# Own rows' queries and gates in a hybrid decoder step: weights stationary instead of moving

**Profile.** One profiled execution on the slowest core, in us unless ns is written; L12 is line 12 of the kernel. 1 busy time (PEld: TensorE's weight loads), 2 busy tenths in 40 slices (PEclk: granted clock), 3 DMA queues, 4 the chain that ended last, 5 costly groups with the idle time before them and its releaser, 6 DMA issues.

```text
span 944.9 us, 13620 instructions; the slowest of 8 cores (939.2 to 944.9 us)
## 1 busy us (share of the span) xinstructions
PE 909.6 (96%) x5533; PEld 689.3 (73%) x5533; DVE 601.6 (64%) x640; ACT 547.8 (58%) x708; POOL 82.2 (9%) x132
## 2 busy tenths in 40 slices
PE   4899999999999999999999999999999999999986
PEld 4778988999889988888879756556666666666543
DVE  5885653443333343345252479999998898897886
ACT  5756643433323333334242479998888887877764
POOL 0000000000101100100101001121100101002011
PEclk9999999999999999999999999999999999999998
DMA  8699967479985246365566799999999999999992
GB/s 262 222 272 249 239 184 217 152 222 243 202 254 166 94 162 239 108 228 171 178 210 201 246 322 346 343 310 343 344 343 323 344 342 342 332 337 346 338 337 87
DMA packets 34227, 240.90 MB, mean 255 GB/s; under 512 B 5048, under 2 KB 5208, under 8 KB 8232
## 3 DMA queue, kind: packets, MB, share of 16 engines
q1 hardware_dynamic: 30692, 227.81, 76.5%
q0 software_dynamic: 3472, 12.21, 4.0%
HBM read 237.63 MB, written 19.12 MB: 272 GB/s over the span
## 4 chain that ended last, share of the span: by engine, by line
PE 78%; DMA 10%; DVE 6%; ACT 3%; issue 1%; SPq 1%; ACTq 0%; DVEq 0%
PE unit_a L514 5%; PE unit_b L514 5%; PE unit_a L515 5%; PE unit_a L516 5%; PE unit_b L515 5%; PE unit_b L516 5%; DMA w_raw<-in_w_up 4%; DMA w_raw<-in_w_down 4%; DVE w_low L1327 3%; PE unit_a L493 3%; PE unit_b L493 3%; PE unit_b L494 3%; PE unit_a L494 3%; PE unit_a L495 3%; PE unit_b L495 3%; DMA w_raw<-in_w_own 2%
## 5 line engine op out<-in xcount | busy, mean ns | idle before, releaser
L1327 DVE TENSOR_TENSOR w_low<-w_raw,w_high 128x1024 fp32r<-128x1024 f32 (+1 forms) x286 | 448.1, 1607 | 72.2 <-ACT w_high L981 71.7
L981 ACT ACTIVATE w_high<-w_raw 128x1024 fp32r<-128x1024 f32 (+1 forms) x286 | 378.2, 1363 | 188.1 <-PE unit_b L516 127.3
L514 PE MATMUL unit_a<-x_parts,w_high 128*128 128x260 f32 x400 | 115.4, 288 | 2.8 <-DVE w_low L1327 2.8
L514 PE MATMUL unit_b<-x_parts,w_high 128*128 128x258 f32 x400 | 115.3, 288 | 0.0
L515 PE MATMUL unit_a<-x_parts,w_high 128*128 128x260 f32 x400 | 114.3, 286 | 0.0
L516 PE MATMUL unit_a<-x_parts,w_low 128*128 128x260 f32 x400 | 113.7, 284 | 0.0
L515 PE MATMUL unit_b<-x_parts,w_high 128*128 128x258 f32 x400 | 113.5, 284 | 0.0
L516 PE MATMUL unit_b<-x_parts,w_low 128*128 128x258 f32 x400 | 112.2, 281 | 0.0
L1346 DVE TENSOR_TENSOR unit<-unit_b,inv_rms 128x258 f32<-128x258 f32 x27 | 11.5, 427 | 156.5 <-PE unit_b L516 156.4
L514 PEld LDWEIGHTS unit_a<-x_parts,w_high 128*128 128x128 f32 x400 | 76.4, 191 | 7.7 <-issue 6.4
L514 PEld LDWEIGHTS unit_b<-x_parts,w_high 128*128 128x128 f32 x400 | 75.2, 188 | 1.8 <-issue 1.6
(11 more groups left out here) (356 smaller groups left out, 1429.8 us busy)
## 6 DMA issues: line engine op xcount, KB each, us to landing
w_raw<-in_w_up SPq DMA_DIRECT2D x88, 1024.0 KB, 16.1
w_raw<-in_w_down SPq DMA_DIRECT2D x44, 1024.0 KB, 27.8
w_raw<-in_w_units SPq DMA_DIRECT2D x27, 1024.0 KB, 9.0
w_raw<-in_w_own SPq DMA_DIRECT2D x20, 1024.0 KB, 7.7
w_raw<-in_w_out SPq DMA_DIRECT2D x12, 1024.0 KB, 6.1
out_k_moved<-in_cache_k SPq DMA_DIRECT2D x14, 584.0 KB, 11.3
out_v_moved<-in_cache_v SPq DMA_DIRECT2D x14, 584.0 KB, 13.8
w_raw<-in_w_out_late SPq DMA_DIRECT2D x4, 1024.0 KB, 6.3
```

Source lines behind the costliest of these rows:

```text
L514: pe.matmul(out, WH[s][:, w], XH[:, k, t], start=k == 0, stop=False)
L981: act.activation(WH[part][:, n], RAW[slot][:, n], ACT.Copy).then_inc(hi_done, 2 // len(pieces(c)))
L1327: dve.tensor_tensor(WL[part][:, n], RAW[slot][:, n], WH[part][:, n].bitcast(F32), ALU.subtract).then_inc(lo_done, 2 // len(pieces(c)))
```

**Old kernel.**

| what | before |
|---|---|
| median of 3 runs | 946.27 us (944.68 to 946.65) |
| the profiled execution: its time, and its span on the slowest core | 946.67 us, 944.9 us |
| TensorE busy with matmuls, whole span | 909.6 us (96%) |
| VectorE, ScalarE busy, whole span | 601.6 us (64%), 547.8 us (58%) |
| chain that ended last, by engine | PE 78%, DMA 10%, DVE 6%, ACT 3% |
| 100 to 140 us: PE busy, DMA share | 39.65 of 40 us, 0.80 |
| 220 to 260 us: PE busy, DMA share | 39.65 of 40 us, 0.97 |
| 650 to 900 us (FFN): PE busy, DMA share | 248.35 of 250 us, 1.00 |

**Computes.**

```python
xn = rms_norm(x, g_attn_norm)
proj = xn @ w_in                       # D = 2048 in, float32
qa, ka, va, ga, za, qb, kb, vb = jnp.split(proj, ...)
log_a = jax.nn.log_sigmoid((za @ w_gate_up + b_gate).astype(F32)) / GLA_TAU
...
q_dec = qc * jnp.exp(cum)              # qc from qa, scaled by dk ** -0.5
...
o_a = rms_norm(o_a, g_gla_norm.reshape(GLA_HEADS, GLA_DV)).reshape(b, t, GLA_V_W)
o_a = (o_a * jax.nn.silu(ga.astype(F32))).astype(x.dtype)
```

**Patch.** Own chunks now keep 128 x 128 blocks of the weights stationary. For each of the 16 contraction tiles, four blocks f of 128 features are taken; the high weights are passed by both parts of x in one matmul of 140 columns (70 high, 70 low), the low weights by the 70 high columns. A group now fills both `own` banks, features on the partitions, with the two parts side by side; VectorE adds them and multiplies by the inverse RMS. The transposes of the window queries are gone, and the GLA queries and gates are used with features on the partitions. Beside this, a chunk of the first 12 units reports when its first half is done (`half_done`), and ScalarE starts on the first half of a later chunk that takes the same buffers at that point.

```diff
         def own(g, kc):
             c = OWN_C[g][kc]
-            if kc == 0 and g >= 2:
-                pe.wait_ge(own_read, g - 1)
-            panel(c, OB[g % 2][0:NT, :], lambda k: XH[:, k, 0:NT], lambda k: XL[:, k, 0:NT], kc)
+            if kc == 0 and g:
+                pe.wait_ge(own_read, 2 * g)
+            s = PARTS[c][0]
+            for j in range(KC):
+                if j % 2 == 0:
+                    pe.wait_ge(lo_done, 2 * c + 1 + j // 2)
+                k = KC * kc + j
+                for f in range(4):
+                    w = slice(j * N + f * P, j * N + (f + 1) * P)
+                    out = OB[f // 2][:, f % 2 * 2 * NT:(f % 2 + 1) * 2 * NT].rearrange("p (i t) -> p i t", i=2)
+                    pe.matmul(out, WH[s][:, w], X2[:, k, :, 0:NT], start=k == 0 and f % 2 == 0, stop=k == KT - 1, skip_group_check=True)
+                    ins = pe.matmul(out[:, 0, :], WL[s][:, w], XH[:, k, 0:NT], start=False, stop=k == KT - 1, skip_group_check=True)
+                if j == KC // 2 - 1:
+                    ins.then_inc(half_done, 1)
+            ins.then_inc(chunk_done, 1)
...
-        for i in range(2):
-            pe.wait_ge(own_read, 4 + i)
-            turn_rows(TB[i], QB[i], qt_done)
...
         def hi(c, between=None):
...
-            if before is not None:
+            by_half = before is not None and before < BY_HALF
+            if by_half:
+                act.wait_ge(half_done, before + 1)
+            elif before is not None:
                 act.wait_ge(chunk_done, before + 1)
...
+                if by_half and n.start:
+                    act.wait_ge(chunk_done, before + 1)
                 act.activation(WH[part][:, n], RAW[slot][:, n], ACT.Copy).then_inc(hi_done, 2 // len(pieces(c)))
...
-        def query_out(dst, g):
+        def own_out(dst, g):
             dve.wait_ge(chunk_done, OWN_C[g][3] + 1)
-            dve.tensor_scalar(dst, OB[g % 2][0:NT, :], SM[0:NT, 2:3], SCALE, ALU.mult, ALU.mult).then_inc(own_read, 1)
+            for i in range(2):
+                v = OB[i][:, 0:4 * NT].rearrange("p (f i t) -> p f t i", f=2, i=2)
+                dve.tensor_reduce(dst[:, 2 * i:2 * i + 2, :], v, mybir.AxisListType.X, ALU.add).then_inc(own_read, 1)
+
+        def own_scale(dst, g, by):
+            dve.wait_ge(own_read, 2 * g + 2)
+            dve.tensor_tensor(dst, dst, by[:, 0:NT].unsqueeze(1).broadcast_to([P, 4, NT]), ALU.mult).then_inc(own_done, 1)
...
         lo(5)
+        own_out(QAT[:, :, :], 0)
         lo(6)
```

More of the change, by code:

```diff
@@ L134 @@
 X_TILES = ((0, 2), (2, 4), (4, 8), (8, 12), (12, 16))
+BY_HALF = UNIT_C[12]
 LAG = 2
@@ L226, in build @@
     assert r <= g
-    QB = [place(f"q_rows{i}", [NT, N], o_q + i * N * 4)[0] for i in range(2)]
     o = g
@@ L264, in build @@
     OSQ, _ = place("gla_squares", [NT, D], o_h)
+    OR, _ = place("gla_rows", [NT, GH * DV], o_h)
     RAW[3], o = place("w_raw3", [P, CW], o_h)
@@ L273, in build @@
     o_u = o
-    QA, _ = place("gla_q_rows", [NT, N], o)
     KES, o = place("k_to_end_sample", [NT, N], o)
-    SG, o = place("gate", [NT, GH * DV], o)
+    SG, r = place("gate_t", [P, 2 * GH, NT], o)
+    QAT, r = place("gla_q_t", [P, GH, NT], r)
+    RQ, r = place("inv_rms_scaled", [P, NT], r)
+    o += GH * DV * 4
+    assert r <= o
     KAN, o = place("gla_k_own", [NT, GH * DK], o)
@@ L378, in build @@
     x_free, hi_done, lo_done, chunk_done, half_a = sem("x_free"), sem("hi_done"), sem("lo_done"), sem("chunk_done"), sem("half_a")
+    half_done = sem("half_done")
     za_high, ws_high, ws_mask, ws_done, za_ones = [sem(n) for n in ("za_high", "ws_high", "ws_mask", "ws_done", "za_ones")]
@@ L386, in build @@
     ke_done, gp_done, gt_done, gt_read = sem("ke_done"), sem("gp_done"), sem("gt_done"), sem("gt_read")
-    at_done, at_read, st_done, st_read, qt_done, qt_read = sem("at_done"), sem("at_read"), sem("st_done"), sem("st_read"), sem("qt_done"), sem("qt_read")
+    at_done, at_read, st_done, st_read = sem("at_done"), sem("at_read"), sem("st_done"), sem("st_read")
+    rq_done, own_done, silu_own, gained, qd_read = sem("rq_done"), sem("own_done"), sem("silu_own"), sem("gained"), sem("qd_read")
     o_done, o_sq, o_read, inc_done, state_done, ot_done, ot_read, gm_hi, gm_lo = [sem(n) for n in (
@@ L516, in unit_half @@
                 ins = pe.matmul(out, WL[s][:, w], XH[:, k, t], start=False, stop=k == KT - 1)
+                if x == 1 and k == KT // 2 - 1 and c < BY_HALF:
+                    ins.then_inc(half_done, 1)
             ins.then_inc(half_a if x == 0 else chunk_done, 1)
@@ L603, in scores @@
             pe.wait_ge(unit_read, 2 * (12 + 2 * h) + 2)
-            pe.wait_ge(qt_read, 2)
+            pe.wait_ge(own_done, 5)
             pe.wait_ge(k_old_in, 16 * (h + 1))
@@ L668, in first_unit @@
                     ins.then_inc(half_a if x == 0 else chunk_done, 1)
+            if k == KT // 2 - 1:
+                ins.then_inc(half_done, 1)
         def gate_rank(a, b):
@@ L760, in _ @@
         pe.wait_ge(g_read, 5)
-        pe.wait_ge(gp_done, 3)
         turn_rows(M0, EQ, gt_done)
@@ L766, in _ @@
         turn_unit(8)
+        pe.wait_ge(gp_done, 1)
         turn_rows(M1, EK, gt_done)
@@ L771, in _ @@
         turn_unit(9)
-        pe.wait_ge(gt_read, 1)
+        pe.wait_ge(qd_read, 1)
         turn_rows(M0, ES, gt_done)
@@ L777, in _ @@
         turn_unit(10)
-        pe.wait_ge(gt_read, 2)
+        pe.wait_ge(gt_read, 1)
         for h in range(GH):
@@ L791, in _ @@
         pe.wait_ge(ke_done, 4)
-        pe.wait_ge(gt_read, 4)
+        pe.wait_ge(qd_read, 3)
         pe.wait_ge(at_read, 1)
@@ L807, in _ @@
         pe.wait_ge(s0_in, 16)
+        pe.wait_ge(own_read, 10)
         for h in range(GH):
@@ L814, in _ @@
         unit_half(13, 0)
+        pe.wait_ge(gp_done, 3)
         for h in range(GH):
@@ L818, in _ @@
         ins.then_inc(inc_done, 1)
-        pe.wait_ge(gp_done, 5)
-        pe.wait_ge(qt_read, 2)
         for h in range(GH):
@@ L846, in _ @@
                 pe.wait_ge(turn_read, 28)
-                turn_rows(T0, SG, ot_done)
-                turn_rows(T1, SG[:, 2 * DV:4 * DV], ot_done)
+                turn_rows(T0, OR, ot_done)
+                turn_rows(T1, OR[:, 2 * DV:4 * DV], ot_done)
             if h in EARLY:
@@ L1096, in gate_silu @@
         def gate_silu(i):
-            act.wait_ge(chunk_done, OWN_C[1 + i][3] + 1)
-            act.wait_ge(rn_done, 1)
-            act.activation(SG[:, i * N:(i + 1) * N], OB[(1 + i) % 2][0:NT, :], ACT.Silu, scale=SM[0:NT, 2:3]).then_inc(own_read, 1)
+            act.wait_ge(own_done, 2 + i)
+            act.activation(SG[:, 4 * i:4 * i + 4, :], SG[:, 4 * i:4 * i + 4, :], ACT.Silu).then_inc(silu_own, 1)
         def decay_parts_high():
@@ L1150, in _ @@
                 act.activation(ET[:, :, :], M1[:, 0:2 * GH].rearrange("p (h x) -> p h x", x=2), ACT.Exp, scale=1.0 / TAU).then_inc(g_read, 1)
-            if u == 8:
-                act.wait_ge(gt_done, 1)
-                act.activation(QDT[:, :, :], four(M0), ACT.Copy).then_inc(gt_read, 1)
             if u == 9:
@@ L1156, in _ @@
                 act.activation(KDT[:, :, :], four(M1), ACT.Copy).then_inc(gt_read, 1)
[L1157 to L1161, removed]
             for g, kc in AFTER[u]:
@@ L1172, in _ @@
             act.activation(ST[:, 2 * i:2 * i + 2, :], MB[i][:, :].rearrange("p (h v) -> p h v", h=2), ACT.Copy).then_inc(st_read, 1)
-        for i in range(2):
-            act.wait_ge(qt_done, i + 1)
-            act.activation(QT[:, 4 * i:4 * i + 4, :], four(TB[i]), ACT.Copy).then_inc(qt_read, 1)
         hi(UNIT_C[13] + 1)
@@ L1454, in _ @@
             dve.tensor_tensor(ZS[2 * RANK:4 * RANK, t], ZA[2 * RANK:4 * RANK, t], ZS[2 * RANK:4 * RANK, t].bitcast(F32), ALU.subtract).then_inc(zs_done, 1)
-        query_out(QA[:, :], 0)
+        dve.tensor_scalar(RQ[:, :], RN[:, 0:NT], SCALE, None, ALU.mult).then_inc(rq_done, 1)
+        dve.wait_ge(rq_done, 1)
+        own_scale(QAT[:, :, :], 0, RQ)
         def log_decay():
@@ L1491, in own_decays @@
             dve.wait_ge(g_read, 4)
-            dve.wait_ge(own_read, 1)
-            dve.tensor_tensor(EQ[:, :], EQ[:, :], QA[:, :], ALU.mult).then_inc(gp_done, 1)
             dve.tensor_tensor(EK[:, :], EK[:, :], KAN[:, :], ALU.mult).then_inc(gp_done, 1)
-            dve.tensor_tensor(ES[:, :], ES[:, :], QA[:, :], ALU.mult).then_inc(gp_done, 1)
             dve.tensor_tensor(EE[:, :], EE[:, :], KAN[:, :], ALU.mult).then_inc(gp_done, 1)
-            dve.wait_ge(gp_done, 4)
+            dve.wait_ge(gp_done, 2)
             dve.tensor_scalar(KES[:, :], EE[:, :], MASKS[0:NT, 4:5], None, ALU.mult).then_inc(gp_done, 1)
@@ L1503, in _ @@
             lo(UNIT_C[u] + 1)
+            if u == 3:
+                own_out(SG[:, 0:4, :], 1)
+                own_scale(SG[:, 0:4, :], 1, RN)
+            if u == 7:
+                own_out(SG[:, 4:8, :], 2)
+                own_scale(SG[:, 4:8, :], 2, RN)
             if u == 10:
-                dve.wait_ge(g_done, 4)
```

(25 more changed lines are left out.)

**Outcome.** The edit cost 2.6% of the run time.

The kernel became slower: 970.87 us median (965.99 to 973.98) against 946.11 us, a ratio of 1.0261 with a 95% interval of 1.0243 to 1.0279, about 25 us. The profile after is of an execution of 970.17 us.

A forecast was written before the change was run, and what follows sets the result against it. TensorE was taken to bound the kernel at full clock: 7.5 us for 14 chunks plus about 1.5 us in the start-up, less about 0.5 us each for transposes and earlier parts, about 8 us more: 954 us, range 945 to 963.

The forecast's parts named there:

- the load argument: Own chunks: fresh loads of 128 weight columns, not moving columns, limit the matmuls; a tile takes 0.82 us, 0.13 us more.
- TensorE sets the pace ... at full clock: Where the change acts, 140 to 180 us: TensorE busy 40.00 of 40 us at full clock, VectorE and ScalarE under half.
- The start-up's share: First six of 20 own chunks, where parts and DMA are waited for: about 1.5 us added.
- The price of a load: Own chunks' matmuls with fresh 128-column loads: 0.10 us each, 0.82 us a tile, 7.5 us lost over 14 chunks.
- The rival of the prediction: Own chunks: fp32r loads hide better, 0.068 us a matmul, 0.54 us a tile, near 935 us; over 0.2% faster: chance 0.22.
- What was expected to cost nothing: VectorE's sums of the two parts are small and banks are read while a unit runs; no wait expected.
- The earlier start of the parts: ScalarE's start on the next parts after half a chunk: about 0.5 us taken off.

**Why the prediction was wrong.**

**The direction and the load argument held, the size did not.** Forecast were 954 us, 8 us slower, in a range of 945 to 963 us; measured were 970.87 us, 25 us slower. The main cause of the loss is TensorE's clock in the start-up: from about 38 to 79 us the slowest core runs at half clock, and with only the columns of the first six own chunks' matmuls raised from 140 and 70 to 256, all loads and waits kept, the clock stays at full and the kernel takes 957.19 us. That is 13.7 us of the 25; those extra columns cost by themselves, as an estimate, some 96 pairs x 0.020 = 1.9 us, so that the clock's share is nearer 15.6 us. It can be more: in one execution of the changed kernel a core that kept its clock (mean 0.998) had a span of 948.0 us and the slowest core (0.974) one of 970.3 us, 22.3 us apart in the same kernel.

**The step that failed: "TensorE sets the pace ... at full clock".** The prediction read a granted clock of 1.00 from the stretch of 140 to 180 us of the kernel before and took it to be the clock of the changed kernel. But the change alters the work that the clock was granted for: before, an own matmul passed 512 columns in 0.23 us; after, a pair of matmuls (140 columns on the high weights, 70 on the low) passes 210 in 0.222 us, with TensorE busy all the while. The clock fell on all eight cores of the profiled execution with such chunks in a row, on two of them without any pause over 0.05 us before it, and stayed at half for about 41 us on the slowest although TensorE was busy for 8.00 of 8 us. The Trainium skill, "TensorE: Matmul & The Clock Gate", section "Part 1: The HAM clock gate", says that the throttled state is the default and that activity releases it; this trace agrees that the clock answers to what the array does, and its rows show that the busy time of the matmul row is not the measure to read it by.

**The start-up's share was put far too small.** About 1.5 us were allowed for the six own chunks there, because parts and DMA are waited for. From the first own matmul to the next unit the slowest core took 42.0 us instead of 23.9 us, 18.1 us more. The waits did absorb work (one pause of 0.99 us instead of 4.68 us in three), but at half clock a pair took 0.43 us instead of 0.222 us, and the sums of squares and part of the next unit were slow as well. With the wide matmuls, at full clock, the same stretch took 26.8 us.

**The price of a load was right in kind and somewhat small.** The forecast was 0.10 us for a matmul with a fresh load of 128 columns, 0.82 us a tile and 7.5 us for 14 chunks; its own terms give a little less, 8 x 0.10 = 0.80 us a tile, 0.11 us more than before, and 56 x 0.11 = 6.2 us. Measured are 0.111 us and 0.89 us, and for the 14 later chunks 14 x 4 x (0.89 - 0.69) = 11.2 us. That loads are the limit is shown by what is ruled out: with 512 columns a pair instead of 210 in those 14 chunks the kernel took 961.69 us, 4.5 us more than with wide matmuls in the start-up alone, where the columns' own time, at one a cycle of 2.4 GHz, would have been 28 us, and the first pair of a chunk, whose loads can run beside the matmuls ahead of it, takes 0.14 us, so that a matmul has no fixed price of 0.111 us. The Trainium skill, "TensorE: Matmul & The Clock Gate", section "LDWEIGHTS (loading the stationary operand)", puts a load at its columns divided by 1.2 in nanoseconds, by estimate 107 ns for 128; the 111 ns a matmul measured agree with it within 4%. The rival of the prediction, loads that hide so that a matmul takes 0.068 us (a figure that it takes from no row), is seen only in that first pair.

**With the clock held, the sum nearly closes.** With the wide matmuls in the start-up 11.3 us remain over the kernel before. Of them 11.1 us are the later chunks by their pairs. The six wide chunks cost 6 x (16 x 0.243 - 12 x 0.23) = 6.8 us more than the old ones, and against that stand 3.6 us less of TensorE's pauses in the start-up (1.05 us instead of 4.68 us on the slowest cores), about 1.7 us from a short half-clock moment that the slowest core had before (58.7 to 62.0 us, behind a pause of 2.11 us), and 0.5 us of transposes: 12.1 us reckoned, 11.3 us measured. For the change itself there is only the core that kept its clock: 948.0 us, against 937.1 to 942.3 us of the cores of the kernel before with a mean clock of 0.997. That is 6 to 11 us more, around the 8 us forecast; but part of that is luck, as the later chunks alone cost more than the whole forecast, and no trace of that core shows what it gained elsewhere.

**What was expected to cost nothing did so.** VectorE's sums of the two parts take 0.44 us each, and TensorE shows no wait for the banks to be read; VectorE's busy time rises by 4.6 us in all. One of the groups of the changed kernel (line, engine, operation, form and count | busy us, mean ns | idle):

```profile
L1370 DVE TENSOR_REDUCE q_t<-own 128x140 f32<-128x280 f32 x4 | 1.6, 441 | 0.0
```

The earlier start of the parts, for which 0.5 us were taken off, is worth nothing that can be measured: alone in the kernel before it gave 945.52 us against 945.88 us, and undone in the changed kernel it left 971.38 us.

**What stays open.** Why the clock falls just there is not shown. A pause is not needed: on two cores it fell with none over 0.05 us, and pauses of 1.94 and 1.50 us between 512-column matmuls did not bring it down. But some 16 to 33 short pairs came before the fall, and two short chunks in a row later in the kernel, 32 pairs, ran at full clock on every core. Nor was it tried at how many columns between 210 and 512 a pair the clock holds, or why some cores recover at the sums of squares and others a unit later, and a single one did not fall.

**What to carry to other kernels.**

Before the stationary and the moving operand are swapped to save columns, count the loads: with 128 fresh weight columns for each matmul, the fp32r pairs here took 0.111 us a matmul with 140 and 70 columns in turn and 0.12 us with 256, so eight short matmuls lost to three long ones with fewer than half the loads. When a change makes matmuls shorter than their loads, do not carry the granted clock over from the profile before; look at the places where such matmuls stand in a row, and read the clock column and not the busy time. Where short matmuls must be in such a place, passing more columns beside them can be nearly free, and here it made the changed kernel 14 us faster.

**What the runs showed of the hardware that was not expected.**

TensorE ran for some 40 us at half clock without any idle time on the slowest core, every core of the profiled execution lost its clock at about the same place, two of them without a pause, and a kernel with more columns per matmul and otherwise the same work was 13.7 us faster. The fall came only in the start-up, where four short own chunks stand in a row and two more follow; single ones of 3.5 us, some 16 us apart with units between them, and twos of 7.1 us ran at a granted clock of 1.00 throughout. A pause of 2.11 us in the kernel before was followed by a half-clock stretch of only 3.3 us, with units' matmuls of 260 columns behind it.
